# Short convolution and sliding means moved from VectorE to GpSimd, two column tiles of the first projection as three fp32r products

## The diff under test

The short convolution and the sliding means leave VectorE's program and stand in GpSimd's, ahead of the first layer norm. A tap of the short convolution becomes two instructions there (multiply, then add) where VectorE took one. On GpSimd the product with the gate tile 14, 15 or 16 follows each tile's convolution in program order. Tiles 2 and 3 of the first projection become three fp32r products; ScalarE and VectorE make the high and low part of their weights (`z0_hi`, `z0_lo`, 128 x 2048). The semaphores are renamed and merged accordingly (those hunks are left out).

```diff
@@ -70,6 +70,8 @@
 SHIFTED = 3
 WARM = 20
+SHORT_STEPS = 3 * 6
+MEAN_STEPS = 4 + 6
 HEADS = 8
 DH = 64
@@ -206,6 +208,9 @@
         zw_raw = [None, slot(1), slot(3), slot(0), ring_at(CH, KT * P)]
         zw_lo = [None, ring_at(CH, CH, ring_r), ring_at(3 * CH, CH, ring_r), ring_at(0, CH, ring_r), ring_at(CH, KT * P, ring_r)]
         zw_hi = [None, ring_at(2 * CH, CH, ring_r), vr(20480, CH), vr(0, CH), ring_at(CH + KT * P, KT * P, ring_r)]
+        z0_raw = ring_at(CH // 2, CH // 2)
+        z0_lo = ring_at(CH // 2, CH // 2, ring_r)
+        z0_hi = rowvec_r[:, 0:2 * D]
         z = v(4096, 17 * S).rearrange("p (j t) -> p j t", j=17)
         UP = 544
         upad = v(12800, NC_T * UP).rearrange("p (i t) -> p i t", i=NC_T)
@@ -557,6 +562,46 @@
             pool.dma_start(slot_dram.rearrange("(p n) o -> p (n o)", p=CAP).bitcast(I32), a["table0"]).then_inc(s["table_zeroed"], 16)
+            def shifted_sum(out, buf, lo, shift, hi=P):
+
+                return pool.tensor_tensor(out[lo:hi], buf[lo:hi, POOL_PAD:PP], buf[lo:hi, POOL_PAD - shift:PP - shift],
+                                         ALU.add)
+
+            pool.wait_ge(s["consts_in"], 16 * 9)
+            pool.wait_ge(s["pads_ready"], 1)
+
+            def short(i):
+                pool.wait_ge(s["z_evac"], 8 + 2 * i)
+                step(pool.tensor_tensor(cpad[:, i, CONV_B - 1:CONV_B - 1 + S], z[:, CG[i], :], z[:, BV[i], :], ALU.mult))
+                o = z[:, CG[i], :]
+                tap = z[:, BV[i], :]
+                for k in range(CONV_B):
+                    w = pcol("conv_b_w", i * CONV_B + k)
+                    if k == 0:
+                        step(pool.tensor_scalar(o, cpad[:, i, 0:S], w, None, ALU.mult))
+                    else:
+                        step(pool.tensor_scalar(tap, cpad[:, i, k:k + S], w, None, ALU.mult))
+                        step(pool.tensor_tensor(o, o, tap, ALU.add))
+
+            for i in range(NC_T):
+                short(i)
+                pool.wait_ge(s["z_evac"], BG[i] + 1)
+                pool.tensor_tensor(z[:, BG[i], :], z[:, BG[i], :], z[:, CG[i], :], ALU.mult).then_inc(s["short_ready"], 1)
+
+            pool.wait_ge(s["conv_ready"], 1)
+            for i in range(2):
+                win, src, dst = pwin[:, i, :], ppad[:, i, :], z[:, PL[i], :]
+                pool.wait_ge(s["z_evac"], PL[i] + 1)
+                step(shifted_sum(win[:, POOL_PAD:PP], src, 0, 1))
+                if i == 1:
+                    four = upad[:, 0, :]
+                    step(shifted_sum(four[:, POOL_PAD:PP], win, 0, 2))
+                    step(shifted_sum(win[:, POOL_PAD:PP], four, 0, 4))
+                step(shifted_sum(dst, win, P // 2, 2 if i == 0 else 8))
+                step.mark(pool.tensor_tensor(dst[0:P // 2], win[0:P // 2, POOL_PAD:PP], invcnt[0:P // 2, i, :], ALU.mult))
+                step(pool.tensor_tensor(dst[P // 2:P], dst[P // 2:P], invcnt[P // 2:P, i, :], ALU.mult))
+                pool.tensor_tensor(dst, dst, src[:, POOL_PAD:PP], ALU.subtract).then_inc(s["pool_in_ready"], 1)
+
             pool.wait_ge(s["ln_rows_in"], 32)
             for i in range(TT):
                 pool.wait_ge(s["hn_ready"], TT)
@@ -694,6 +739,8 @@
             act.wait_ge(s["xT_in"], 32)
             act.activation(x_hi[:, 0:KT // 2, :], xT[:, 0:KT // 2, :], ACT.Copy).then_inc(s["zhi_done"], 1)
             act.activation(x_hi[:, KT // 2:KT, :], xT[:, KT // 2:KT, :], ACT.Copy).then_inc(s["zhi_done"], 1)
+            chunk(act, 0)
+            act.activation(z0_hi, z0_raw, ACT.Copy).then_inc(s["z0_hi"], 1)
             z_hi(1)
             for j in range(17):
                 dst = ppad[:, j - PL[0], POOL_PAD:PP] if j in PL else z[:, j, :]
@@ -1166,16 +1213,17 @@
             pe.wait_ge(s["xT_in"], 32)
             for j in range(2):
                 first_tile(j, range(2, KT)).then_inc(s["z_ready"], 1)
-            chunk(pe, 0)
-            for j in range(2, 4):
-                first_tile(j, range(KT)).then_inc(s["z_ready"], 1)
-
             def z_tile(j):
                 c = j // 4
                 pe.wait_ge(s["zlo_done"], 2 + c)
-                pe.wait_ge(s["z_evac"], j - 3)
-                hi, lo = (w[c].rearrange("p (k c) -> p k c", k=KT) for w in (zw_hi, zw_lo))
-                at = (j % 4) * P
+                if c == 0:
+                    pe.wait_ge(s["z0_lo"], 1)
+                    hi, lo = (w.rearrange("p (k c) -> p k c", k=KT) for w in (z0_hi, z0_lo))
+                    at = (j % 2) * P
+                else:
+                    pe.wait_ge(s["z_evac"], j - 3)
+                    hi, lo = (w[c].rearrange("p (k c) -> p k c", k=KT) for w in (zw_hi, zw_lo))
+                    at = (j % 4) * P
                 for k in range(KT):
                     ins = product(bank[j % 4][:, :], hi[:, k, at:at + P], lo[:, k, at:at + P], x_hi[:, k, :], x_lo[:, k, :],
                                   k == 0, k == KT - 1)
@@ -1190,19 +1238,19 @@
                                     stop=(k == NC_T - 1), skip_group_check=True)
                 return ins
-            for j in range(4, 17):
+            for j in range(2, 17):
                 z_tile(j)
             pe.wait_ge(s["consts_in"], 16 * 9)
             pe.wait_ge(s["conv_ready"], NC_T)
-            accumulate(bank[4][:, :], [(ones, z[:, t, :]) for t in AV]).then_inc(s["asum_ready"], 1)
+            accumulate(bank[4][:, :], [(ones, z[:, t, :]) for t in AV]).then_inc(s["csum_ready"], 1)
             pe.wait_ge(s["z_evac"], 17)
             for i in range(NC_T):
                 pe.wait_ge(s["short_ready"], i + 1)
                 for g in range(4):
                     mix(g, [NC_T + i])
             pe.wait_ge(s["sq_ready"], NC_T)
-            accumulate(bank[5][:, :], [(ones, z[:, t, :]) for t in AG]).then_inc(s["var_ready"], 1)
+            accumulate(bank[5][:, :], [(ones, z[:, t, :]) for t in AG]).then_inc(s["csum_ready"], 1)
             mix(4, range(NC_T, 2 * NC_T))
             for i in range(2):
                 pe.wait_ge(s["pool_in_ready"], i + 1)
@@ -1705,13 +1753,9 @@
                 dve.wait_ge(s["zhi_done"], q + 1)
                 dve.tensor_tensor(x_lo[:, half, :], xT[:, half, :], x_hi[:, half, :].bitcast(F32), ALU.subtract)\
                    .then_inc(s["zlo_done"], 1)
+            dve.wait_ge(s["z0_hi"], 1)
+            dve.tensor_tensor(z0_lo, z0_raw, z0_hi.bitcast(F32), ALU.subtract).then_inc(s["z0_lo"], 1)
             z_lo(1)
-
-            def shifted_sum(out, buf, lo, shift, hi=P):
-
-                return dve.tensor_tensor(out[lo:hi], buf[lo:hi, POOL_PAD:PP], buf[lo:hi, POOL_PAD - shift:PP - shift],
-                                         ALU.add)
-
             dve.wait_ge(s["consts_in"], 16 * 9)
             dve.wait_ge(s["pads_ready"], 1)
@@ -1738,39 +1782,10 @@
             conv(2)
-            def short(i):
-                dve.wait_ge(s["z_evac"], 8 + 2 * i)
-                step(dve.tensor_tensor(cpad[:, i, CONV_B - 1:CONV_B - 1 + S], z[:, CG[i], :], z[:, BV[i], :], ALU.mult))
-                o = z[:, CG[i], :]
-                for k in range(CONV_B):
-                    w = pcol("conv_b_w", i * CONV_B + k)
-                    if k == 0:
-                        step(dve.tensor_scalar(o, cpad[:, i, 0:S], w, None, ALU.mult))
-                    else:
-                        step(dve.scalar_tensor_tensor(o, cpad[:, i, k:k + S], w, o, ALU.mult, ALU.add))
-
-            for i in range(NC_T):
-                short(i)
-                dve.wait_ge(s["z_evac"], BG[i] + 1)
-                dve.tensor_tensor(z[:, BG[i], :], z[:, BG[i], :], z[:, CG[i], :], ALU.mult).then_inc(s["short_ready"], 1)
-
-            dve.wait_ge(s["asum_ready"], 1)
+            dve.wait_ge(s["csum_ready"], 1)
             step(dve.tensor_scalar(mu_a, bank[4][:, :], 1.0 / C_CONF, None, ALU.mult))
             for i in range(NC_T):
                 dve.tensor_tensor(z[:, AV[i], :], z[:, AV[i], :], mu_a, ALU.subtract).then_inc(s["mean_ready"], 1)
-
-            for i in range(2):
-                win, src, dst = pwin[:, i, :], ppad[:, i, :], z[:, PL[i], :]
-                dve.wait_ge(s["z_evac"], PL[i] + 1)
-                step(shifted_sum(win[:, POOL_PAD:PP], src, 0, 1))
-                if i == 1:
-                    four = upad[:, 0, :]
-                    step(shifted_sum(four[:, POOL_PAD:PP], win, 0, 2))
-                    step(shifted_sum(win[:, POOL_PAD:PP], four, 0, 4))
-                step(shifted_sum(dst, win, P // 2, 2 if i == 0 else 8))
-                step.mark(dve.tensor_tensor(dst[0:P // 2], win[0:P // 2, POOL_PAD:PP], invcnt[0:P // 2, i, :], ALU.mult))
-                step(dve.tensor_tensor(dst[P // 2:P], dst[P // 2:P], invcnt[P // 2:P, i, :], ALU.mult))
-                dve.tensor_tensor(dst, dst, src[:, POOL_PAD:PP], ALU.subtract).then_inc(s["pool_in_ready"], 1)
             def wo_low(rows, n, ready):
```

(20 more changed lines are left out.)

## The program it belongs to

```python
def multiscale_pool(v, pool_w, pool_scale):
    b, s, _ = v.shape
    vg = v.astype(jnp.float32).reshape(b, s, N_POOL_GROUPS, POOL_GROUP)
    cs = jnp.cumsum(vg, axis=1)
    means = []
    for g, w in enumerate(POOL_WINDOWS):
        c = cs[:, :, g]
        prev = jnp.pad(c[:, : s - w], ((0, 0), (w, 0), (0, 0)))
        cnt = jnp.minimum(jnp.arange(1, s + 1), w).astype(jnp.float32)[None, :, None]
        means.append((c - prev) / cnt)
    pooled = (jnp.stack(means, axis=2) - vg).astype(v.dtype)
    mixed = jnp.einsum("bsgc,gcd->bsgd", pooled, pool_w)
    return mixed.reshape(b, s, D_POOL) * pool_scale

def hybrid_mixer(x, w_in, conv_a_w, conv_a_b, ln_a_g, ln_a_b, conv_b_w, pool_w, pool_scale, w_out):
    z = x @ w_in
    a_val, a_gate, b_gate, c_gate, b_val, pool_in = jnp.split(z, IN_SPLITS, axis=-1)
    u = a_val * jax.nn.sigmoid(a_gate)
    u = causal_depthwise_conv(u, conv_a_w) + conv_a_b
    y_a = jax.nn.silu(layer_norm(u, ln_a_g, ln_a_b))
    y_b = b_gate * causal_depthwise_conv(c_gate * b_val, conv_b_w)
    y_c = multiscale_pool(pool_in, pool_w, pool_scale)
    return jnp.concatenate([y_a, y_b, y_c], axis=-1) @ w_out
```

```python
def first_block(...):
        mix = hybrid_mixer(x, w_in[i], conv_a_w[i], ...)
        h = layer_norm(DEEPNORM_ALPHA * x + mix, ln1_g[i], ln1_b[i])
        ffn = moe_ffn(h, router_w[i], ...)
        ple = jax.nn.sigmoid(h @ ple_w_gate[i]) * (p[i] @ ple_w_proj[i])
        x = layer_norm(DEEPNORM_ALPHA * h + ffn + ple, ln2_g[i], ln2_b[i])
```

## The kernel as it stood

| | us |
|---|---|
| median of 3 runs | 2046.77 (2046.32 to 2047.15) |
| the profiled execution's own time | 2047.47 |
| span of the profile | 2045.5 |
| PE busy | 2017.0 (99%) |
| DVE busy | 1517.7 (74%) |
| ACT busy | 1189.6 (58%) |
| POOL busy | 480.1 (23%) |

### Its profile

The page is one execution under the profiler, slowest core; times in us unless marked ns, Lnnn a source line. Parts: engine busy times, 40 slices in busy tenths (PEclk is TensorE's granted clock), DMA queues, the critical chain, the costliest instruction groups (busy, mean ns, idle before and its releaser), DMA issues.

```text
span 2045.5 us, 26242 instructions
## 1 busy us (share of the span) xinstructions
PE 2017.0 (99%) x9176; PEld 1607.3 (79%) x9176; DVE 1517.7 (74%) x1368; ACT 1189.6 (58%) x1183; POOL 480.1 (23%) x249
## 2 busy tenths in 40 slices
PE   8999999999999999999999999989999999999998
PEld 4865488888888888888888888868888878888887
DVE  5987499999999999999999999974784443333333
ACT  3132287888787878787878788853125631222222
POOL 0005323353434343434343434310000000000000
PEclk9999999999999999999999999999999999999999
DMA  6232599999999999999999999932231213232321
GB/s 230 93 144 86 204 394 404 396 400 395 397 393 391 388 391 392 391 393 388 389 389 393 389 392 388 373 139 83 73 93 62 83 43 117 98 103 91 115 83 41
DMA packets 79077, 521.91 MB, mean 255 GB/s; under 512 B 10368, under 2 KB 10896, under 8 KB 22160
## 3 DMA queue, kind: packets, MB, share of 16 engines
q1 hardware_dynamic: 66560, 484.14, 59.6%
q0 software_dynamic: 8912, 29.57, 5.7%
q10 hardware_dynamic: 3552, 7.46, 1.1%
HBM read 500.53 MB, written 18.60 MB: 254 GB/s over the span
## 4 chain that ended last, share of the span: by engine, by line
PE 93%; DVE 4%; DMA 1%; ACT 1%; issue 1%; SPq 0%; DVEq 0%; ACTq 0%
PE bank L1151 27%; PE bank L1153 26%; PE bank L1152 26%; PE bank L1143 4%; PE bank L1497 1%; PE bank L1160 1%; PE bank L1340 1%; PE bank L1189 1%; PE bank L1300 1%; PE bank L1576 1%; PE bank L1557 1%; DVE ring_r L1924 1%; PE bank L1592 1%; DMA ring<-in_wmoe 1%; DMA ring<-in_wd 0%
## 5 line engine op out<-in xcount | busy, mean ns | idle before, releaser
L1924 DVE TENSOR_TENSOR ring_r<-ring,room_r 128x2048 fp32r<-128x2048 f32 x384 | 864.6, 2292 | 81.3 <-ACT room_r L783 81.3
L783 ACT ACTIVATE room_r<-ring 128x2048 fp32r<-128x2048 f32 x384 | 724.4, 1912 | 40.0 <-PE bank L1153 35.2
L1152 PE MATMUL bank<-ring_r,room_r 128*128 128x512 f32 x1744 | 680.1, 390 | 0.0
L1151 PE MATMUL bank<-room_r 128*128 128x512 f32 x1576 | 628.6, 399 | 4.2 <-ACT bank L851 3.9
L1153 PE MATMUL bank<-room_r 128*128 128x512 f32 x1568 | 613.1, 391 | 0.0
L1152 PEld LDWEIGHTS bank<-ring_r,room_r 128*128 128x128 f32 x1744 | 328.6, 188 | 67.3 <-issue 3.3
L1151 PEld LDWEIGHTS bank<-room_r 128*128 128x128 f32 x1576 | 296.5, 188 | 70.1 <-issue 12.5
L1153 PEld LDWEIGHTS bank<-room_r 128*128 128x128 f32 x1568 | 294.7, 188 | 63.3
L1151 PE MATMUL bank<-room_r,ring_r 128*128 128x512 f32 x520 | 203.7, 392 | 1.5 <-DVE room_r L2248 0.9
L1153 PE MATMUL bank<-room_r,ring_r 128*128 128x512 f32 x512 | 199.5, 390 | 0.0
L612 POOL DMA_INDIRECT sum_rows<-room,idx_row x31 | 84.1, 2712 | 362.7 <-ACT room L860 322.3
(11 more groups left out here) (294 smaller groups left out, 2273.0 us busy)
## 6 DMA issues: line engine op xcount, KB each, us to landing
ring<-in_wmoe SPq DMA_DIRECT2D x384, 1024.0 KB, 11.3
ring<-in_wf SPq DMA_DIRECT2D x33, 1024.0 KB, 4.8
ring<-in_wd SPq DMA_DIRECT2D x7, 2048.0 KB, 9.3
ring<-in_wp SPq DMA_DIRECT2D x14, 1024.0 KB, 4.9
ring<-in_wo SPq DMA_DIRECT2D x2, 2048.0 KB, 9.2
ring<-in_wd SPq DMA_DIRECT2D x2, 1024.0 KB, 8.9
room<-in_xtok ACTq DMA_DIRECT2D x1, 2048.0 KB, 12.8
h_rows<-room POOLq DMA_DIRECT2D x4, 512.0 KB, 3.0
```

The lines of the kernel that those rows point to most:

```text
L783: act.activation(w_hi[pair(first, s_)], raw_w[ORDER[s_]], ACT.Copy)\
L1151: pe.matmul(out, x_hi, w_hi, start=start, stop=False, skip_group_check=True)
L1152: pe.matmul(out, x_hi, w_lo, start=False, stop=False, skip_group_check=True)
L1924: dve.tensor_tensor(w_lo[i], raw_w[i], w_hi[pair(first, s_)].bitcast(F32), ALU.subtract)\
```

## A guess before measuring

TensorE was taken as the chain, waiting for VectorE's third long convolution; GpSimd's 29 us of delays move its end from 104 to near 133 us, so TensorE restarts 25 us later: 2071 us, between 2057 and 2083.

## Measured

The edit cost 1.1% of the run time.

| | us |
|---|---|
| before, median | 2046.96 (2046.32 to 2048.02) |
| after, median of 4 | 2071.07 (2067.66 to 2071.84) |
| ratio | 1.0113, 95% interval 1.0098 to 1.0128 |
| profiled execution after: own time, span | 2067.66, 2065.8 |

The kernel is 24.1 us slower, and the prediction of 2071 us is met to 0.1 us. The way there is another than predicted. The profiled execution is the fastest of the four, 20.2 us above the one profiled before (2047.47).

What follows compares the result with a forecast made beforehand.

Steps and rivals of the forecast that it cites:

- The engines do not run side by side: VectorE and GpSimd: a two-input VectorE instruction beside a GpSimd one waits for its end, 2.84 us instead of 0.69.
- They take turns, so the third convolution ends near 133 us: VectorE's third long convolution: taps alternate with GpSimd's instructions, so it ends near 133 us instead of 104.
- Each GpSimd instruction delays a convolution by its own length: VectorE's second and third long convolutions: each GpSimd instruction, 1.2 us with two inputs, delays them by its own length.
- One-input instructions take about 0.7 us on GpSimd: GpSimd's moved work: nine of the 28 instructions have one input, assumed 0.7 us each.
- the sum that gave 29 us: Delay of the convolutions by 28 GpSimd instructions: 19 x 1.2 + 9 x 0.7 = 29 us.
- If GpSimd gets fewer turns, the convolution is earlier but the means are late, a loss of some 15 us: Alternative at the third convolution: it ends earlier but GpSimd's means come late, a loss of some 15 us.
- the path predicted: TensorE, needing the third convolution at once, restarts 25 us later than at 107.34, and nothing behind gives that back.
- Two tiles give back 2.8 us: Tiles 2 and 3 on TensorE: 5.5 us each instead of 6.9, so it arrives at 104.5 us.

## Afterwards

### Why the time was met, and what was wrong on the way to it

**The main cause.** Two-input instructions of GpSimd and of VectorE on SBUF do not run beside each other, so the work that was moved to GpSimd still lay end to end with VectorE's, and it took longer there. Where the last 18 plain TensorE passes of the mixer's output projection start, behind the second mean, this had cost 18.1 of the 24.1 us. After the change GpSimd's first gate product (short convolution times gate tile 14) stood from 93.7 to 107.6 us while VectorE ran the taps of the third long convolution; then 26 more GpSimd instructions ran one behind the other, 36.5 us, and TensorE could take up the last mean at 144.1 us, where it had taken up the means without a wait at 125.2. With that convolution cut to two taps, and nothing else changed, the gate product took 1.28 us instead of 13.88 and the last 18 passes started at 134.1 us instead of 145.1 (126.9 before the change). So of the 18.1 us that were lost up to there, 10.9 went to the exclusion, and 7.2 remain with VectorE mostly out of the way: GpSimd's own chain, which begins with gate tile 14 at 94.2 us and even then takes 38.0 us for its 27 instructions.

The Trainium skill, SBUF — State Buffer, section "Who interferes with whom", states that a VectorE instruction with two SBUF inputs contends with a GpSimd instruction that reads SBUF. The traces agree: 13.88 us against 1.28 for the same gate product, with and without the taps.

**"The engines do not run side by side": right for two inputs on both sides**, and read from the trace before the change, where a 0.69 us instruction of VectorE took 2.84 us and ended 0.55 us after GpSimd's. **Too strong for GpSimd's one-input multiplies:** after the change a tap of the second convolution, 0.75 us alone, took 1.77 us beside an add of GpSimd and ended 0.55 us after it, while a tap beside a multiply took 1.18 us and, by the profile, ended 0.33 us before that multiply did.

**"They take turns, so the third convolution ends near 133 us": wrong, the decisive step of the prediction.** It ended at 108.1 us. VectorE's taps overlap by some hundredths of a microsecond, and GpSimd did not get in between them for 12.6 us, about 19 taps. It got in only at the break before the convolution's last instruction. With each tap made to wait for the one before it, GpSimd got in within 0.6 us, the convolution ended at 121.5 us, and TensorE waited 17.1 us for it. So gaps let GpSimd in. But overlapping taps do not always keep it out. Beside the second convolution GpSimd came in ahead of the first tap and then had its turns among overlapping taps. And in the kernel with the three short convolutions first it came in among the overlapping taps of the third convolution, out of 3.3 us of idleness: its gate product there took 1.29 us, no wait at all. What decides whether GpSimd gets a turn or stands still is open.

The Trainium skill, SBUF — State Buffer, section "Summary: rules for kernel authors", says that of two such instructions the second one to issue blocks until the first finishes. Where turns were taken between instructions of two inputs that fits: the tap beside the add ended 0.55 us after it. The 13.88 us do not fit, since the product waited for about 19 instructions, not one, and neither does the tap that ended 0.33 us before the multiply; here the measurement decides.

**"Each GpSimd instruction delays a convolution by its own length": too large.** With only the means on GpSimd, 12 two-input instructions of about 1.26 us each delayed the third convolution by 11.2 us, 0.93 each. A one-input multiply held up a tap of the second convolution by about 0.4 us (1.18 us in place of 0.75).

**"One-input instructions take about 0.7 us on GpSimd": wrong.** A multiply by a column took 1.56 us, more than the 1.26 of a two-input one. But the sum that gave 29 us was one of delays, and a multiply delays a convolution by less than the 0.7 us assumed. So both of its terms were too large: with the measured delays, 19 x 0.93 + 9 x 0.4 make an estimate of 21 us. Where the turns were taken from the second convolution on, with the three short convolutions first, the third convolution still ended at 131.0 us, near the 133 predicted, because all 33 GpSimd instructions, not 28, were done before its end.

**"If GpSimd gets fewer turns, the convolution is earlier but the means are late, a loss of some 15 us": this is what happened,** and it cost 18.1 us by the end of the stage. That the time was met to 0.1 us is luck: the path predicted was to cost 25 us, the one taken cost 18.1, and the other 6.0 of the 24.1 us are not in this stage, and the prediction has no term for them. That the loss was large on either path is not luck, since the two engines' work lay mostly end to end: the last 18 passes started 17.1 us late where the engines took turns through the third convolution, 26.0 us late where they did so through the second and third, and 18.1 us late where GpSimd stood still in the third.

**"Two tiles give back 2.8 us": about right at TensorE, worth nothing measurable at the end.** After the change the last pass of the 17 tiles started at 103.4 us instead of 107.0, and 0.8 of these 3.6 us are an earlier start. With the tiles' part of the change alone the kernel took 2046.92 us against 2047.07, because VectorE's last mean then came 1.2 us after TensorE wanted it.

**Left out: the clock.** After its waits TensorE ran at the lower clock, 6.75 us for eight passes that take 3.60. After the change GpSimd's chain hides this; where TensorE waited 17.1 us for the convolution, the sum behind it took 5.35 us instead of 2.74.

**Open.** The profiled execution lost 20.2 us, of which 18.1 by the last 18 passes and about 1.6 in a spell at 0.60 of the clock from 204 to 208 us, which the kernel before does not show. The median lies 3.4 us above this execution, and no trace of the slower ones was taken. The kernels with gaps between the taps of the third convolution, and with the means back on VectorE, start the last 18 passes within 1.1 us of the changed kernel, and yet have medians 5 to 7 us lower. Between the profiled executions (2063.97 and 2064.72 against 2067.66) part of this can be seen: neither of the two shows the spell near 206 us, and each is about another 1.2 us shorter near 1395 us, where the granted clock of the changed kernel was 0.50 from 1393 to 1398 us, and that of the kernel with the means back 0.66 from 1390 to 1395 us. Why the clock differed, and the rest of the difference between the medians, is unexplained.

### What to carry to other kernels

Idle time of GpSimd is not free capacity while VectorE runs two-input instructions on SBUF: look in the trace for an instruction of one engine that takes longer beside the other and ends when the other is done, and price a move as if the two streams lay end to end, with GpSimd's longer instructions. Placing such work where VectorE waits for something else should avoid the collision; that was not tried here. A gain on one engine ends at the slack of the next (here 2.8 us against about 1 us).

### What was not expected of the hardware

- GpSimd starved: an overlapped stream of 0.67 us VectorE instructions kept one GpSimd instruction out for 12.6 us, in two kernels alike (13.88 and 13.90 us in all), while gaps of some hundredths of a microsecond let it in within 0.6 us.
- The same overlapping taps did not always keep it out: in the kernel with the short convolutions first a gate product came in among them without a wait (1.29 us), and GpSimd then got turn after turn, so that 29 taps took 32.4 us instead of 19.3.
- A one-input multiply of GpSimd runs largely beside VectorE's two-input taps: it took 1.88 us instead of 1.56, and the tap 1.18 us instead of 0.75.
- On GpSimd a 128 x 512 float32 multiply by a column (1.56 us) is slower than an add of two tensors (1.26 us). The Trainium skill, GPSIMD Engine Reference, section "Engine selection", has two-input work about twice as slow there as on VectorE, which 1.26 against 0.69 us bears out, and one-input work at roughly line rate, which 1.56 us against 0.49 on VectorE does not.
